# Channel mixing with the down-projection in half blocks among five up-projection steps of the next tile

**Profiler page.** The page is one execution under the profiler, slowest core; times in us unless marked ns, Lnnn a source line. Parts: engine busy times, 40 slices in busy tenths (PEclk is TensorE's granted clock), DMA queues, the critical chain, the costliest instruction groups (busy, mean ns, idle before and its releaser), DMA issues. The chain is left out here.

```text
span 2536.1 us, 38246 instructions; the slowest of 8 cores (2497.1 to 2536.1 us)
## 1 busy us (share of the span) xinstructions
PE 2032.2 (80%) x11168; PEld 973.2 (38%) x11168; DVE 1747.1 (69%) x2670; ACT 1180.2 (47%) x2291; POOL 422.9 (17%) x771
## 2 busy tenths in 40 slices
PE   0277668889898898888858058989898989898997
PEld 0133334444444344444423023434343434343433
DVE  2076687979989798988953048585858585857683
ACT  0253444656756465665433036363636362535351
POOL 3000221010100100100000023131313131313111
PEclk9988789989999999989879579999999999999998
DMA  9916593333443423433223910111111111111001
GB/s 179 140 34 100 87 176 79 100 130 71 126 108 126 109 88 113 99 116 84 90 67 112 313 52 26 67 34 63 38 56 45 51 51 51 50 42 51 34 34 59
DMA packets 93913, 218.69 MB, mean 86 GB/s; under 512 B 30224, under 2 KB 52880, under 8 KB 92304
## 3 DMA queue, kind: packets, MB, share of 16 engines
q1 hardware_dynamic: 38304, 155.43, 18.3%
q0 software_dynamic: 44720, 43.52, 12.0%
q10 hardware_dynamic: 10688, 17.30, 2.0%
HBM read 219.38 MB, written 57.67 MB: 109 GB/s over the span
## 5 line engine op out<-in xcount | busy, mean ns | idle before, releaser
L1139 PE MATMUL ps_all<-sb_h2T,sb_wup 128*128 128x512 bf16 x2816 | 653.6, 387 | 68.2 <-DVE sb_acc L1227 65.9
L927 DVE SCALAR_TENSOR_TENSOR sb_cacc<-sb_u,sb_dv,sb_cacc 128x512 f32<-128x512 bf16 x960 | 647.4, 745 | 0.1
L1139 PEld LDWEIGHTS ps_all<-sb_h2T,sb_wup 128*128 128x128 bf16 x2816 | 270.3, 99 | 436.6 <-issue 151.8
L1190 ACT ACTIVATE sb_acc<-ps_all,sb_colv 128x512 f32<-128x512 f32 x352 | 273.1, 778 | 328.1 <-PE ps_all L1139 204.0
L1224 DVE SCALAR_TENSOR_TENSOR sb_acc<-ps_all,sb_colv,sb_acc 128x511 f32<-128x511 f32 x352 | 261.6, 743 | 119.1 <-ACT sb_tail L1194 117.3
L1154 PE MATMUL ps_all<-sb_wdn,sb_pr 128*128 128x512 bf16 x1408 | 309.2, 381 | 5.1 <-DVE sb_pr L1234 5.1
L1227 DVE SCALAR_TENSOR_TENSOR sb_acc<-ps_all,sb_colv,sb_acc 128x510 f32<-128x510 f32 x352 | 263.5, 749 | 38.7 <-DVE sb_acc L1224 2.7
L683 PE MATMUL ps_all<-sb_hT,sb_wg 128*128 128x512 bf16 x1024 | 266.7, 409 | 13.0 <-DMA sb_wg<-w_conv_o 11.0
L1078 POOL TENSOR_TENSOR sb_acc<-sb_acc,sb_corr 128x2 f32<-128x2 f32 x352 | 116.8, 335 | 547.1 <-DVE sb_acc L1227 547.1
L641 PE MATMUL ps_all<-sb_Qz,sb_KT 128*128 128x512 bf16 x480 | 143.3, 314 | 79.7 <-ACT sb_PT L808 79.5
L1154 PEld LDWEIGHTS ps_all<-sb_wdn,sb_pr 128*128 128x128 bf16 x1408 | 138.4, 98 | 173.6 <-issue 9.3
(11 more groups left out here) (146 smaller groups left out, 2501.8 us busy)
## 6 DMA issues: line engine op xcount, KB each, us to landing
sb_wg<-wgss SPq DMA_DIRECT2D x56, 768.0 KB, 4.4
sb_xin<-x SPq DMA_DIRECT2D x32, 512.0 KB, 4.4
sb_xres<-x SPq DMA_DIRECT2D x32, 512.0 KB, 4.6
x1s<-sb_xres SPq DMA_DIRECT2D x32, 512.0 KB, 2.9
sb_xpre<-x1s SPq DMA_DIRECT2D x32, 512.0 KB, 3.2
sb_xr<-x1s SPq DMA_DIRECT2D x32, 512.0 KB, 3.3
out<-sb_xr SPq DMA_DIRECT2D x32, 512.0 KB, 2.6
wupb<-w_up POOLq DMA_DIRECT2D x8, 1408.0 KB, 16.1
```

The source lines that it names most:

```text
L927: dve.scalar_tensor_tensor(out=a, in0=u2[t % 2][:, cc, k:k + T], scalar=wcol, in1=a, op0=ALU.mult, op1=ALU.add).then_inc(s_conv, 1)
L1139: mm = pe.matmul(ubank(g), lhsT=wup[:, dc, cch * 128:(cch + 1) * 128], rhs=h2T[t % 2][:, dc, :], start=(dc == 0), stop=(dc == 7))
L1190: act.activation(out=acc[g % 6][:], in_=ubank(g), func=AF.Identity, scale=colv[:, O_WFF + 88 + cch:O_WFF + 89 + cch], bias=colv[:, O_BFF + ...
```

**Timings so far.**

| | before |
|---|---|
| median of 3 runs | 2540.27 us |
| lowest, highest | 2537.98, 2665.13 us |
| profiled execution, own time | 2537.49 us |
| profiled execution, span of the slowest core | 2536.1 us |
| busy TensorE, VectorE, ScalarE, GpSimd | 2032.2, 1747.1, 1180.2, 422.9 us |
| DMA, mean over the span | 86 GB/s |

**Reference program.**

```python
SEQ, D_MODEL, D_FF = 4096, 1024, 2816

def conv_ffn(h, w_up, w_dw, b_dw, w_down):
    u = causal_dwconv(h @ w_up, w_dw, b_dw)      # width 3
    val, gt = jnp.split(u, 2, axis=-1)
    return (jax.nn.gelu(gt) * val) @ w_down

h = rms_norm(x, g_pre_ffn) * (1.0 + sc_f) + sh_f
y = conv_ffn(h, w_up, w_dw_ffn, b_dw_ffn, w_down)
x = x + gt_f * rms_norm(y, g_post_ffn)
```

**Modification.** The order of channel mixing is laid out anew. A down block is split into two halves of 512 output columns, 22 matmuls each, and the eight halves of a tile stand behind up steps 2, 2, 3, 4, 4, 5, 6, 6 of the next tile. The square and the root of a block ("sq") are a step of their own behind its second half, and its "post" on VectorE, with the transfers, stands one up step later. The "pre" steps move from up steps 4, 6, 12, 14 to 6, 8, 13, 15, and the "turn" steps from 9, 11, 17, 19 to 10, 12, 17, 19. `pr` gets 28 slots instead of 26.

```diff
-NPR = 26
+NPR = 28
 def ffn_order():
     order = []
     last = None
+    after = [[] for c in range(22)]
+    for p in range(8):
+        c = (2, 2, 3, 4, 4, 5, 6, 6)[p]
+        after[c].append(("down", p))
+        if p % 2:
+            after[c].append(("sq", p // 2))
+            after[c + 1].append(("post", p // 2))
     for t in range(NT):
         for c in range(22):
             order.append(("up", t, c))
             if last is not None:
                 order.append(last)
             last = ("prod", t, c)
-            if t and c == 2:
-                order.append(("down", t - 1, 0))
-            if t and c == 3:
-                order.append(("post", t - 1, 0))
-                for b in range(1, 4):
-                    order += [("down", t - 1, b), ("post", t - 1, b)]
+            if t:
+                order += [(k, t - 1, b) for k, b in after[c]]
             if t + 1 < NT:
-                order += [("pre", t + 1, b) for b in range(4) if c == (4, 6, 12, 14)[b]]
-                order += [("turn", t + 1, q) for q in range(4) if c == (9, 11, 17, 19)[q]]
+                order += [("pre", t + 1, b) for b in range(4) if c == (6, 8, 13, 15)[b]]
+                order += [("turn", t + 1, q) for q in range(4) if c == (10, 12, 17, 19)[q]]
             if c == 21:
                 order.append(("edge", t, 0))
     order.append(last)
     for b in range(4):
-        order.append(("down", NT - 1, b))
-    for b in range(4):
-        order.append(("post", NT - 1, b))
-    return order
+        order += [("down", NT - 1, 2 * b), ("down", NT - 1, 2 * b + 1), ("sq", NT - 1, b)]
+        if b:
+            order.append(("post", NT - 1, b - 1))
+    return order + [("post", NT - 1, 3)]
...
                         elif kind == "down":
-                            j = 4 * t + c
+                            b, half = c // 2, c % 2
+                            j = 4 * t + b
                             if c == 0:
                                 pe.wait_ge(s_prod, 22 * (t + 1))
...
-                            if j >= 2:
-                                pe.wait_ge(s_pn, 2 * (j - 2) + 1)
+                            if j >= 2 and half == 0:
                                 pe.wait_ge(s_pn, 2 * (j - 2) + 2)
                             for k in range(22):
                                 slot = (t * 22 + k) % NPR
-                                for half in range(2):
-                                    mm = pe.matmul(bank(2 * (c % 2) + half), lhsT=pr[:, slot, c * 128:(c + 1) * 128],
-                                                   rhs=wdn[:, k, half * 512:(half + 1) * 512], start=(k == 0), stop=(k == 21))
-                            mm.then_inc(s_down, 1)
+                                mm = pe.matmul(bank(2 * (b % 2) + half), lhsT=pr[:, slot, b * 128:(b + 1) * 128],
+                                               rhs=wdn[:, k, half * 512:(half + 1) * 512], start=(k == 0), stop=(k == 21))
+                            if half:
+                                mm.then_inc(s_down, 1)
```

More of the change, by code:

```diff
@@ L1078, in _ @@
                                 pool.tensor_tensor(out=acc[g % 6][:, 0:2], in0=acc[g % 6][:, 0:2], in1=corr[:, cch, :], op=ALU.add).then_inc(s_fix, 1)
-                        elif kind == "post":
+                        elif kind == "sq":
                             j = 4 * t + c
```

**After the run.** Faster: a run takes 0.86% less time than it did.

The changed kernel takes 2516.06 us (median) against 2540.27 us before, 24.2 us less. Both medians include slow executions (two of five before, one of five after); the fast ones alone give a ratio of 0.9914, with an interval of 0.9888 to 0.9941, which is about 22 us less. The change is worth less than 1%, and it is clear of the measurement's scatter.

A forecast was written before the change was run, and what follows sets the result against it. The prediction took TensorE as the engine to keep busy, held back by VectorE in consecutive up-projections. Seven tiles gain 0.7 us, six 2.45 us more: 4.9 + 14.7 = 19.6 us, so about 2521 us, range 2502 to 2540.

The forecast's parts named there:

- VectorE holds back the up steps in a row: Channel mixing, between last down and next first down: 21 up steps take 87.6 us, VectorE needing 3.68 us each, TensorE 3.45.
- the first of two waits per tile would vanish because a post comes to lie in it: First pair of squares, behind the last down: VectorE does that block's post while ScalarE waits; 2.45 us vanish in six tiles.
- Its size, 2.45 us per tile: VectorE's stand behind ScalarE's first wait for a square's input rows: 2.45 us in each of six tiles, 14.7 us together.
- moving three up steps between the downs is worth 0.7 us per tile: Up steps 4, 5, 6 go between the downs, where VectorE has time to spare: 3 x (3.68 - 3.45) = 0.7 us per tile.
- the second pair keeps its wait: Second pair of squares in each tile: it keeps its distance of two steps and its wait, so no gain there.
- half blocks cost nothing and their banks come free in time: Down-projection: halves do the same matmuls, and their reuse of banks waits for post steps that end well before; no cost.
- The way to a slower kernel, transposes too close behind the squares: Transposes two steps behind each pair's second square, not three: TensorE standing 2.5 us at twelve pairs loses 30 us, about 2551 us.
- the new places of squares and transposes do nothing without the post: Forecast for a follow-up run, not the main prediction: both VectorE waits stay, tile period 129.7 us, total 2537 to 2543 us.

**Why the prediction was right, and what its sum left out.**

The main cause of the gain: in each tile ScalarE, which works in order, waits some 2 to 3 us for the input rows of the second square of a pair, and VectorE, which paces the up steps, stood 2.45 us behind the first such wait. The change lets the wait be and puts VectorE's last post of the down-projection into it. A tile took 130.31 us before and takes 126.27 us now; with the post put into the wait but the downs left in a row it took 126.91 us. The spreading of the downs, the larger part of the diff, gives little.

A second part was not forecast. Behind VectorE's wait TensorE stood too, and its granted clock then fell to the lower of its two levels, 1.2 GHz. Over the six tiles in the middle it was there for 27.3 us before (median of the cores) and for 3.4 us after.

- **That VectorE holds back the up steps in a row: right.** Before, 21 of them took 87.8 us, 4.2 us each, where TensorE needs 3.45 us; after, 18 took 74.2 us, 4.1 us each. The stretch is as much paced by VectorE as it was; it is shorter, and has one wait less.
- **That the first of two waits per tile would vanish because a post comes to lie in it: right, and the main term.** ScalarE still waits 1.84 us there, VectorE no longer. With the downs spread but squares and transposes one step later, so that the post was done before the wait, VectorE stood 2.40 us again and a tile took 129.27 us.
- **Its size, 2.45 us per tile: right for the wait, but the wait cost more.** In tiles in which the clock never fell, the kernel before took 128.89 us (mean of two of 48 tiles), and with the post in the wait and the downs in a row 126.31 us (37 of 48): 2.6 us less. Over all 48 tiles the means are 130.12 and 126.84 us, 3.3 us apart. The rest is the clock, which the forecast put at nothing: in one tile TensorE stood 2.54 us behind the wait, then 24 matmuls took 7.03 us at a granted clock of 0.75, where they take 5.51 us at 1.00, and VectorE stood 1.5 us more behind them. Why the clock fell there and not behind the second wait of that tile, where TensorE had stood 2.40 us, stays open.
- **That moving three up steps between the downs is worth 0.7 us per tile: of the right order, not cleanly measured.** The run with the downs in a row and the whole change are 0.64 us apart (126.91 and 126.27 us), but only 0.2 us in tiles in which the clock never fell (126.31 and 126.09 us), and they differ in the places of the squares too. In the last tile, which has no squares and transposes of a successor, it is 0.5 us (113.8 and 113.3 us; before, 114.2 us).
- **That the second pair keeps its wait: right.** VectorE stood 2.36 us there, 2.30 us before.
- **That half blocks cost nothing and their banks come free in time: right.** Between the first and the last half of a tile TensorE has no gap.
- **The way to a slower kernel, transposes too close behind the squares: there, but small.** TensorE waited 0.92 us at one of the two pairs of a tile, where the forecast had put 2.5 us at each of both.
- **That the new places of squares and transposes do nothing without the post: right.** By themselves they gave a ratio of 0.9998 (0.9980 to 1.0016).

The sum came to 19.6 us and 2521 us; 2516 us were measured, a gain of 22 to 24 us. That they lie so close is in part luck: the spreading gave less than its 0.7 us by the cleaner readings, and the clock, about 0.9 us per tile on the mean (an estimate from 3.7 us over all tiles and 2.8 us over those in which it never fell), was not in the sum. The waits were worth more than the change took from them: the kernel before with nothing but the second square of each pair one step later took 2486.27 us, a ratio of 0.9797 (0.9771 to 0.9824); there both waits are gone and the clock is up in 45 of 48 tiles. Whether this adds to the spread downs was not tried.

The Trainium skill says in "DMA: Bandwidth & Descriptors", section "Rules for kernel authors", to issue a DMA early, compute, and wait on its semaphore late. The trace agrees: here the transfer could not be issued earlier, since its one buffer is free only when GpSimd has scaled the rows (issued at 1903.31, the square at 1906.85 us), and with the second square of each pair one up step later a tile took 6.3 us less. In "Perfetto Trace Analysis", section "Optimization Strategy", it says that a kernel whose busiest engine changes over time may gain from interleaving its regimes. The trace agrees in sign only: spreading TensorE's downs among VectorE's up steps gave at most 0.64 us of 127.

**What to carry to other kernels.**

When an engine that works in order waits for a transfer, look at what the pacing engine behind it has to do meanwhile: the wait costs nothing if work that needs not that engine lies there, and here placing one post of 2.5 us, or the waiting instruction one step later, was worth more than rearranging 38 us of matmuls. Price such a wait above its own length if TensorE stands behind it too: here the stand could cost 1.5 us more by the granted clock, and tiles in which the clock never fell were the faster ones in every kernel that had both kinds. So look at the granted clock behind each stand, and not only at the idle time. Where the whole time scatters with a stage that is not touched, compare the time per tile.

**What was not expected of the hardware.**

Half blocks cost TensorE nothing: 22 matmuls in a row into one PSUM bank began 4.75 us before the next group (1857.41 to 1862.16 us), and 44 took 9.50 us (1844.46 to 1853.96 us) both in halves after and with the two banks in turn before (1853.46 to 1862.96 us). The first up step of channel mixing began up to 40 us apart on the eight cores of one run (1449.8 to 1489.9 us), although all run the same program. And the clock: behind one stand of TensorE of 2.54 us the next 24 matmuls took 7.03 us at a granted clock of 0.75, behind another of 2.40 us in the same tile 5.51 us at 1.00.
